# The last normalization of a one-core backbone step: scaling on ScalarE and bias on GpSimd in place of one VectorE operation

## The chip, the cores and the metric

The kernel runs on one core of a Trainium2 chip. The metric is the device time of one execution in microseconds (us), taken as the median of several runs. The engines are called TensorE (PE in the rows; PEld is its weight load), VectorE (DVE), ScalarE (ACT), GpSimd (POOL) and SyncE (SP, whose queue issues most transfers).

## The reference, cut to what matters

One layer of a diffusion backbone over 640 tokens (512 of `x_sample`, 128 of `x_prompt`), D = 1024: a token-mixing part, then 16 routed experts, then a residual and the last layer normalization, whose result is the output.

```python
def layer_norm(x, g=None, b=None):
    mu = jnp.mean(xf, -1, keepdims=True)
    var = jnp.mean(jnp.square(xf - mu), -1, keepdims=True)
    y = (xf - mu) * lax.rsqrt(var + LN_EPS)
    if g is not None:
        y = y * g.astype(jnp.float32) + b.astype(jnp.float32)
...
    u = layer_norm(x) * (1.0 + sc2) + sh2
    x = layer_norm(ALPHA * x + g2 * expert_choice_ffn(u, w_router, w_e_gate, w_e_up, w_e_down), ln2_g, ln2_b)
    return x, s_f, s_b
```

The change is in the last of these calls alone.

## The kernel before, in words

The kernel is written engine by engine: each engine has a function of its own with its instructions in order, and all waits are semaphores set by hand. Nothing is reordered by a scheduler.

Tokens stand in five tiles of 128 (`NT` = 5, tile 4 is the prompt), each 128 partitions by 1024 float32, as `h[:, t, :]` in the SBUF buffer `hbuf`. The experts' loop runs 16 times; in it GpSimd adds each expert's output rows to `y_dram` with two indirect transfers (L1188 and L1191), the last pair of which ends the loop. SyncE waits for all 32 of them (`added`) and reads the five tiles back from `y_dram` into `h` (L396, one semaphore `y_back{t}` each). `y_dram` already holds ALPHA times the residual, so what comes back is the argument of the last normalization.

VectorE then runs the tiles one after another. For tile t it takes the statistics of both halves (L1753), joins them to mean and variance (L1629), subtracts the mean and multiplies by the gain row `ln2row[:, 0, :]` in one pass (L1632, below called the centring), takes the reciprocal of the root that ScalarE has made (L1634; ScalarE's `Sqrt` is L1155), and multiplies by it and adds the bias row `ln2row[:, 1, :]` in another pass (L1755). The centring reads two SBUF tensors, `h` and the gain row in `front`; so does L1755, with the bias row. `settle()` is a wait of VectorE for its own earlier instructions. ScalarE waits for `y` and issues the tile's output (L1157). `V.engine_nop()` is an instruction without work that carries waits and a semaphore. ScalarE and GpSimd have nothing else to compute at this point of the program.

Of the kernel before, what the change touches and what calls it, by code (L numbers as in the profile page):

```python
# [29 lines left out]
ALU = mybir.AluOpType  # L30
ACT = mybir.ActivationFunctionType
AX = mybir.AxisListType.X

P = 128
# [4 lines left out]
NT = TOK // P  # L39
ST = SEQ_S // P  # L40
# [119 lines left out]
def build(nc, T, O):  # L160

    ctx = ExitStack()
    with ctx:
# [5 lines left out]
        def sem(name):  # L169
            if name not in sems:  # L170
                sems[name] = ctx.enter_context(nc.semaphore(name))
            return sems[name]
# [22 lines left out]
        def reg(a, n):  # L195
            return front[:, a:a + n]
# [5 lines left out]
        rstd = stats[:, NT * 14:NT * 15]  # L202
# [25 lines left out]
        h = hbuf[:, :].rearrange("p (t d) -> p t d", t=NT)  # L228
# [70 lines left out]
        ln2row = reg(0, 2048).rearrange("p (j d) -> p j d", j=2)  # L299
# [6 lines left out]
        def slot(s):  # L306
            return ring[:, s * SLOT:(s + 1) * SLOT] if s < 4 else reg(5120 + (s - 4) * SLOT, SLOT)

        def wslot(s, k=KB):
            return slot(s).rearrange("p (k n) -> p k n", k=k)  # L310
# [40 lines left out]
        @block.sync  # L351
        def _(sp):
            sp.dma_start(pk[:, :], T["packed"]).then_inc(sem("loaded"), 16)
            sp.dma_start(feats[0:HY_EMB, 0:TOK], T["const_feats"][0:HY_EMB, 0:TOK]).then_inc(sem("loaded"), 16)
            sp.dma_start(feats[:, TOK:], T["const_feats"][:, TOK:]).then_inc(sem("loaded"), 16)
            sp.dma_start(ck[:, 0:CK_FIRST], T["const_ck"][:, 0:CK_FIRST]).then_inc(sem("loaded"), 16)
            for n, (s, src, before) in enumerate(loads):
                if before:
                    sp.wait_ge(sem(before[0]), before[1])
                dst = slot(s)  # L360
                if src.shape[-1] != SLOT:
                    dst = wslot(s, src.shape[1])
                sp.dma_start(dst, src).then_inc(slot_full[s], 16)
                if n == 4:
                    sp.dma_start(h[:, 0:ST, :], T["x_sample"].rearrange("(t p) d -> p t d", p=P)).then_inc(sem("x_in"), 16)
                    sp.dma_start(h[:, ST, :], T["x_prompt"]).then_inc(sem("x_in"), 16)
                    sp.dma_start(posc, T["pos_col"]).then_inc(sem("x_in"), 16)
                    sp.dma_start(posr, T["pos_row"]).then_inc(sem("x_in"), 16)
                if n == 5:
                    sp.dma_start(ck[:, CK_FIRST:], T["const_ck"][:, CK_FIRST:]).then_inc(sem("loaded_delta"), 16)  # L370
            w_e = [T[w].rearrange("e (k p) n -> p (e k) n", p=P) for w in ("w_e_gate", "w_e_up", "w_e_down")]

            def load(e, s):
                src = w_e[s // 2][:, bass.ds(e * KB + 4 * (s % 2), 4), :]
                sp.dma_start(wslot(s, 4), src).then_inc(slot_full[s], 16)

            for s in range(6):
                sp.wait_ge(sem(last_use[s][0]), last_use[s][1])
                if s == 4:
                    sp.wait_ge(sem("router_mm"), 1)  # L380
                load(0, s)
            sp.wait_ge(sem("u_out"), 16 * NT)
            sp.dma_start(ln2row[:, 0, :], T["ln2_g"].to_broadcast([P, D])).then_inc(sem("ln2_in"), 16)
            sp.dma_start(ln2row[:, 1, :], T["ln2_b"].to_broadcast([P, D])).then_inc(sem("ln2_in"), 16)
            with sp.Fori(1, E) as e:
                for s in range(6):

                    if s < 4:
                        sp.wait_ge(sem("gu_mm"), e * 2 - (1 if s < 2 else 0))
                    else:  # L390
                        sp.wait_ge(sem("down_mm"), e)
                    load(e, s)

            sp.wait_ge(sem("added"), 32 * E)
            for t in range(NT):
                sp.dma_start(h[:, t, :], y_dram[P * t:P * t + P, :]).then_inc(sem(f"y_back{t}"), 16)  # L396

        def spread_gate(pe, mm, which):

            for c in range(2):  # L400
                pe.wait_ge(sem("diag"), 16 * which + KB * (c + 1))
                for k in range(KB):
                    i = mm(bank[SPREAD_BANKS[which][2 * c + k // 4]][:, P * (k % 4):P * (k % 4) + P], ones,
                           diag[:, c, k, :])
                i.then_inc(sem("spread_mm"), 1)
# [495 lines left out]
        def _(act):  # L901
            A = nc.scalar.activation
# [250 lines left out]
            for t in range(NT):  # L1153
                act.wait_ge(sem("moments2"), t + 1)
                A(rstd[:, t:t + 1], mv[:, t, 1:2], ACT.Sqrt, bias=eps_ln).then_inc(sem("root2"), 1)  # L1155
                act.wait_ge(sem("y"), t + 1)
                act.dma_start(O[1][P * t:P * t + P, :] if t < ST else O[0], h[:, t, :]).then_inc(sem("out_done"), 16)  # L1157
            act.wait_ge(sem("out_done"), 16 * (2 + NT))


        @block.gpsimd
        def _(pool):
            for t in range(NT):
                pool.wait_ge(sem("xn2"), t + 1)
                pool.dma_start(u_dram[P * t:P * t + P, :], xn2[:, t, :]).then_inc(sem("u_out"), 16)  # L1165
            pool.wait_ge(sem("u_out"), 16 * NT)

            def gather(n):
                pool.indirect_dma_start(xg[0:CAP, :], None, u_dram,
                                        bass.IndirectOffsetOnAxis(ap=gather_row[0:CAP, n:n + 1], axis=0)).then_inc(sem("gathered"), 16)  # L1170

            pool.wait_ge(sem("gather_row"), 1)
            gather(0)
            for t in range(NT):
                pool.wait_ge(sem("scaled"), t + 1)
                pool.dma_start(y_dram[P * t:P * t + P, :], h[:, t, :]).then_inc(sem("y_start"), 16)
            pool.wait_ge(sem("y_start"), 16 * NT)
            pool.wait_ge(sem("lane_rows"), 2)
            y_halves = y_dram.rearrange("t (j d) -> (t j) d", j=2)
            y_quarters = y_dram.rearrange("t (j d) -> (t j) d", j=4)  # L1180
            for e in range(E):
                pool.wait_ge(sem("xT_mm"), e + 1)
                gather(min(e + 1, E - 1))
                if e:
                    pool.wait_ge(sem("added"), 32 * e)
                    pool.engine_nop().then_inc(sem("ys_free"), 1)
                pool.wait_ge(sem("ys"), e + 2)
                pool.indirect_dma_start(y_halves, bass.IndirectOffsetOnAxis(ap=add_row[:, 0, e:e + 1], axis=0), ys, None,  # L1188
                                        compute_op=ALU.add).then_inc(sem("added"), 16)
                pool.wait_ge(sem("ysc"), e + 2)  # L1190
                pool.indirect_dma_start(y_quarters, bass.IndirectOffsetOnAxis(ap=add_row[:, 1, e:e + 1], axis=0), ysc, None,  # L1191
                                        compute_op=ALU.add).then_inc(sem("added"), 16)


        @block.vector
        def _(dve):
            V = nc.vector
# [312 lines left out]
            for p in range(NT):  # L1510
# [13 lines left out]
                for lev in range(1, LEVELS - 1):  # L1524
# [6 lines left out]
                    for r in range(2):  # L1531
                        t = TILE[r][p]
# [93 lines left out]
            def affine_norm(t, stage, root, nroot, out, rows_in, rows):  # L1626

                bs.settle()
                stage.add(V.bn_aggr(mv[:, t, :], bn[:, t, :]))  # L1629
                stage.settle()  # L1630
                dve.wait_ge(sem(rows_in), 32)
                out.add(V.scalar_tensor_tensor(h[:, t, :], h[:, t, :], mv[:, t, 0:1], rows[:, 0, :], ALU.subtract, ALU.mult))  # L1632
                dve.wait_ge(sem(root), nroot)
                rs.add(V.reciprocal(rstd[:, t:t + 1], rstd[:, t:t + 1]))  # L1634
                rs.settle()
                out.settle()
# [113 lines left out]
            for t in range(NT):  # L1750
                dve.wait_ge(sem(f"y_back{t}"), 16)
                for j in range(2):
                    bs.add(V.bn_stats(bn[:, t, 6 * j:6 * j + 6], h[:, t, 512 * j:512 * j + 512]))  # L1753
                affine_norm(t, m2, "root2", t + 1, s, "ln2_in", ln2row)
                V.scalar_tensor_tensor(h[:, t, :], h[:, t, :], rstd[:, t:t + 1], ln2row[:, 1, :], ALU.mult, ALU.add).then_inc(sem("y"), 1)  # L1755

# [80 lines left out]
```

## Time and profile before

| what | value |
|---|---|
| median of 3 runs | 1540.01 us (1539.88 to 1544.6) |
| the profiled execution's own time | 1536.6 us |
| its span, first to last instruction | 1534.7 us |
| PE / DVE / ACT / POOL busy | 92% / 31% / 16% / 5% |
| experts' loop, from its first gather to its last scatter | about 954.8 to 1505.0 us |
| last normalization, first statistics to last output issue | 1510.75 to 1531.65 us |

The span is taken over instructions; the execution's own time has 1.9 us more around it. Busy shares are averages over stages with different limits: TensorE's 92% comes from the stages ahead of 1500 us, and in the last 27 us it has nothing to do.

### The profile page before, as it was taken

How to read it: one execution, taken by the hardware profiler on the slowest of the kernel's cores; microseconds unless marked ns; L12 is line 12 of the kernel's file. 1: busy time of each engine (PE TensorE's matmuls, PEld its weight loads, DVE VectorE, ACT ScalarE, POOL GpSimd, SP SyncE). 2: the span in 40 equal slices, each digit the busy share in tenths (PEclk: the TensorE clock that was granted, in tenths of full speed). 3: DMA queues.
4: the chain of work that ended last, by engine and by line, in shares of the span. 5: the costliest groups of instructions: out<-in, count | busy, mean ns of one | idle time of the engine just before them, and what ended most of it. 6: DMA issues, size and time to landing. Idle time of an engine off the chain costs nothing.

```text
span 1534.7 us, 24351 instructions
## 1 busy us (share of the span) xinstructions
PE 1414.4 (92%) x10826; PEld 762.0 (50%) x10826; DVE 475.3 (31%) x1079; ACT 239.7 (16%) x463; POOL 71.2 (5%) x63
## 2 busy tenths in 40 slices
PE   4999999998999999999999972999999999999991
PEld 1455554555988885555555431344444443433430
DVE  3412224335566761102102667111111111111115
ACT  3211121313333322100000013000001000000010
POOL 0000000000000000000000000011111111111110
PEclk9999999999999999999999996999999999999996
DMA  9911324312000000423012135799999999999984
GB/s 367 347 66 55 113 106 165 110 55 69 3 2 2 3 3 14 164 110 123 0 56 93 70 146 216 279 360 384 391 393 392 393 393 384 385 393 393 393 335 147
DMA packets 91915, 302.19 MB, mean 197 GB/s; under 512 B 3419, under 2 KB 7515, under 8 KB 90956
## 3 DMA queue, kind: packets, MB, share of 16 engines
q1 hardware_dynamic: 80764, 274.19, 46.4%
q0 software_dynamic: 7680, 17.11, 4.4%
q10 hardware_dynamic: 3408, 9.96, 1.7%
q8 instruction: 50, 0.82, 0.2%
q14 instruction: 13, 0.11, 0.0%
HBM read 283.95 MB, written 17.30 MB: 196 GB/s over the span
## 4 chain that ended last, share of the span: by engine, by line
PE 49%; DMA 14%; DVE 4%; issue 1%; ACT 0%; SPq 0%; POOL 0%; DVEq 0%; POOLq 0%
PE bank L516 48%; DMA ring<-w_e_up_dram 14%; DVE hbuf L1632 1%; DVE misc L1681 0%; DVE front L1486 0%; DVE hbuf L1755 0%; DVE misc L1679 0%; DVE stats L1753 0%; DVE front L1682 0%; PE bank L851 0%; PE bank L544 0%; PE bank L886 0%; DMA front<-u_dram,misc 0%; DMA y_dram<-front,misc 0%; PE bank L457 0%
## 5 line engine op out<-in xcount | busy, mean ns | idle before, releaser
L516 PE MATMUL bank<-front,ring 128*128 128x512 f32 x1768 | 501.3, 444 | 0.9 <-ACT front L934 0.9
L516 PE MATMUL bank<-ring,front 128*32 128x256 f32 (+2 forms) x3296 | 435.6, 462 | 6.5 <-DMA ring<-w_e_up_dram 4.3
L516 PEld LDWEIGHTS bank<-front,ring 128*128 128x128 f32 x1768 | 272.7, 191 | 232.2 <-issue 229.7
L516 PEld LDWEIGHTS bank<-ring,front 128*32 128x32 f32 (+2 forms) x3296 | 175.0, 124 | 265.0 <-issue 214.8
L516 PE MATMUL bank<-front 128*32 128x256 f32 (+3 forms) x2976 | 272.8, 352 | 4.4 <-DVE front L1546 2.4
L516 PEld LDWEIGHTS bank<-front 128*32 128x32 f32 (+3 forms) x2976 | 164.0, 139 | 107.3 <-issue 81.8
L1735 DVE TENSOR_TENSOR front<-bank,front 128x512 f32<-128x512 f32 x16 | 11.1, 692 | 281.0 <-PE bank L516 281.0
L1321 DVE SCALAR_TENSOR_TENSOR front<-bank,pk,front 128x511 f32<-128x511 f32 x64 | 32.2, 545 | 110.2 <-ACT front L954 109.7
L1486 DVE COPY_PREDICATED front<-ck,bank 128x256 f32<-128x256 uint32 (+1 forms) x120 | 52.8, 444 | 24.0 <-PE bank L516 21.7
L1147 ACT ACTIVATE front<-bank 128x512 f32<-128x512 f32 x16 | 9.6, 597 | 279.6 <-PE bank L516 279.6
L516 PE MATMUL bank<-front,misc 64*64 64x64 f32 (+1 forms) x912 | 44.6, 237 | 5.2 <-ACT misc L1069 5.2
L1188 POOL DMA_INDIRECT y_dram<-front,misc x16 | 24.9, 1557 | 441.9 <-DVE front L1744 441.9
L1165 POOL DMA_DIRECT2D u_dram<-front x5 | 2.9, 583 | 912.8 <-DVE front L1615 912.8
L1598 DVE TENSOR_TENSOR front<-bank,front 128x512 f32<-128x512 f32 x8 | 5.5, 692 | 127.0 <-PE bank L516 127.0
L1092 ACT ACTIVATE front<-bank 128x512 f32<-128x512 f32 x20 | 11.9, 597 | 185.8 <-PE bank L516 185.7
L1151 ACT ACTIVATE front<-bank 128x512 f32<-128x512 f32 x16 | 9.6, 597 | 178.6 <-PE bank L886 178.6
L1744 DVE SCALAR_TENSOR_TENSOR front<-bank,misc 128x512 f32<-128x512 f32 x16 | 12.0, 751 | 78.6 <-PE bank L516 78.6
L516 PEld LDWEIGHTS bank<-front,misc 64*64 64x64 f32 (+1 forms) x912 | 32.5, 135 | 5.7 <-ACT misc L1069 5.7
L516 PE MATMUL bank<-misc,front 64*64 64x64 f32 x800 | 33.0, 222 | 2.5 <-DVE front L1477 2.0
L1069 ACT ACTIVATE misc<-bank 128x256 f32<-128x256 f32 (+1 forms) x60 | 23.0, 383 | 77.2 <-PE bank L516 75.3
L953 ACT ACTIVATE front<-bank,pk 128x512 f32<-128x512 f32 x16 | 12.1, 755 | 145.7 <-PE bank L516 145.7
L1321 DVE SCALAR_TENSOR_TENSOR hbuf<-bank,pk,hbuf 128x511 f32<-128x511 f32 (+1 forms) x32 | 16.1, 545 | 60.0 <-ACT hbuf L954 59.8
(237 smaller groups left out, 896.6 us busy)
## 6 DMA issues: line engine op xcount, KB each, us to landing
ring<-w_e_gate_dram SPq DMA_DIRECT2D x32, 2048.0 KB, 19.3
ring<-w_e_up_dram SPq DMA_DIRECT2D x32, 2048.0 KB, 20.2
front<-w_e_down_dram SPq DMA_DIRECT2D x32, 2048.0 KB, 19.8
ring<-w_in_dram SPq DMA_DIRECT2D x11, 2048.0 KB, 9.1
ring<-w_mod_dram SPq DMA_DIRECT2D x10, 2048.0 KB, 11.5
front<-w_mod_dram SPq DMA_DIRECT2D x2, 2048.0 KB, 19.6
ring<-const_dft_f_dram SPq DMA_DIRECT2D x2, 2048.0 KB, 13.6
ring<-w_out_dram SPq DMA_DIRECT2D x2, 2048.0 KB, 7.8
```

The source lines that it names most:

```text
L516: return pe.matmul(out, lhsT, rhs, start=(k == 0), stop=(k == n - 1))
L953: A(d[:, 0:SEQ_S], bank[n % 2][:, :], ACT.Identity, bias=bias, scale=w).then_inc(sem("tap"), 1)
L1069: A(dW[r][z, :, :], bank[4 * r][z, 0:HB * HEADS].rearrange("p (h c) -> p h c", h=HEADS), ACT.Copy) \
L1092: A(dst[:, 0:SEQ_S], bank[n % 2][:, :], f).then_inc(sem("zg"), 1)
L1147: A(sil, bank[0][:, :], ACT.Silu).then_inc(sem("sil"), 1)
L1151: A(hdT.rearrange("p (h j) s -> p h j s", h=2), by_block(6, 0, 64, 4), ACT.Copy).then_inc(sem("hidT"), 1)
L1188: pool.indirect_dma_start(y_halves, bass.IndirectOffsetOnAxis(ap=add_row[:, 0, e:e + 1], axis=0), ys, None, compute_op=ALU.add).then_inc(s ...
L1321: cs_.add(V.scalar_tensor_tensor(out, bank[b][:, o[0] - shift:o[1] - shift], w[:, tap_:tap_ + 1], out, ALU.mult, ALU.add))
L1486: return V.copy_predicated((dMh, dUh)[which][r][part, :, :], m, data)
L1632: out.add(V.scalar_tensor_tensor(h[:, t, :], h[:, t, :], mv[:, t, 0:1], rows[:, 0, :], ALU.subtract, ALU.mult))
L1735: V.tensor_tensor(hd, bank[1][:, :], sil, ALU.mult).then_inc(sem("hid_e"), 1)
L1744: V.scalar_tensor_tensor(ys, bank[7][:, :], aff[:, 0, bass.ds(e, 1)], g2s, ALU.mult, ALU.mult).then_inc(sem("ys"), 1)
```

## The change: what it does

In the last normalization VectorE's second pass (L1755) is replaced by a nop that raises `centred2` when the centring and the reciprocal are through. ScalarE waits for `centred2` and multiplies the tile by `rstd` (an activation `Copy` with a scale). GpSimd waits for that (`scaled2`) and adds the bias row with a `tensor_tensor`, and raises `y`. The outputs are issued by SyncE, behind its read-backs, in place of ScalarE. Everything ahead of the last normalization is as it was.

```diff
             for t in range(NT):
                 sp.dma_start(h[:, t, :], y_dram[P * t:P * t + P, :]).then_inc(sem(f"y_back{t}"), 16)
+            for t in range(NT):
+                sp.wait_ge(sem("y"), t + 1)
+                sp.dma_start(O[1][P * t:P * t + P, :] if t < ST else O[0], h[:, t, :]).then_inc(sem("out_done"), 16)
...
             for t in range(NT):
                 act.wait_ge(sem("moments2"), t + 1)
                 A(rstd[:, t:t + 1], mv[:, t, 1:2], ACT.Sqrt, bias=eps_ln).then_inc(sem("root2"), 1)
-                act.wait_ge(sem("y"), t + 1)
-                act.dma_start(O[1][P * t:P * t + P, :] if t < ST else O[0], h[:, t, :]).then_inc(sem("out_done"), 16)
+                act.wait_ge(sem("centred2"), t + 1)
+                A(h[:, t, :], h[:, t, :], ACT.Copy, scale=rstd[:, t:t + 1]).then_inc(sem("scaled2"), 1)
             act.wait_ge(sem("out_done"), 16 * (2 + NT))
...
+            for t in range(NT):
+                pool.wait_ge(sem("scaled2"), t + 1)
+                nc.gpsimd.tensor_tensor(h[:, t, :], h[:, t, :], ln2row[:, 1, :], ALU.add).then_inc(sem("y"), 1)
...
                 affine_norm(t, m2, "root2", t + 1, s, "ln2_in", ln2row)
-                V.scalar_tensor_tensor(h[:, t, :], h[:, t, :], rstd[:, t:t + 1], ln2row[:, 1, :], ALU.mult, ALU.add).then_inc(sem("y"), 1)
+                V.engine_nop().then_inc(sem("centred2"), 1)
```

The order of VectorE's instructions for the last tile, before (ISA is how a nop is shown; the words in brackets are the semaphores waited for):

```order
L1753 BN_STATS stats<-hbuf 128x6 [waits y_back4]
L1753 BN_STATS stats<-hbuf 128x6
L1629 BN_AGGR stats<-stats 128x2 [waits bn]
L1632 SCALAR_TENSOR_TENSOR hbuf<-hbuf,stats,front 128x1024 [waits ln2_in,moments2]
L1634 RECIPROCAL stats<-stats 128x1 [waits root2]
L1755 SCALAR_TENSOR_TENSOR hbuf<-hbuf,stats,front 128x1024 [waits resid2,rstd]
```

And now (lines are 6 higher in the changed kernel, L1761 is the nop):

```order
L1759 BN_STATS stats<-hbuf 128x6 [waits y_back4]
L1759 BN_STATS stats<-hbuf 128x6
L1635 BN_AGGR stats<-stats 128x2 [waits bn]
L1638 SCALAR_TENSOR_TENSOR hbuf<-hbuf,stats,front 128x1024 [waits ln2_in,moments2]
L1640 RECIPROCAL stats<-stats 128x1 [waits root2]
L1761 ISA [waits resid2,rstd]
```

The 128x1024 pass is gone from VectorE; the nop has its waits, and the next tile's statistics follow it.

GpSimd's last instructions of the changed kernel, from the last pair of indirect transfers on (before, the two transfers were the last):

```order
L1191 DMA y_dram<-front,misc 1312x512 [waits ys]
L1194 DMA y_dram<-front,misc 2624x256 [waits ysc]
L1198 ISA
L1198 TENSOR_TENSOR hbuf<-hbuf,front 128x1024 [waits scaled2] x5
```

Five adds of a whole tile are new, and one ISA instruction without a wait that no line of the source asks for stands ahead of the first: the built program names it a reload of GpSimd's library of functions.

ScalarE's end of the changed kernel, the last two tiles; the one table load of this stage stands, as before, ahead of the first `Sqrt`:

```order
L1158 ACTIVATE stats<-stats,ck 128x1 [waits moments2]
L1160 ACTIVATE hbuf<-hbuf,stats 128x1024 [waits centred2]
L1158 ACTIVATE stats<-stats,ck 128x1 [waits moments2]
L1160 ACTIVATE hbuf<-hbuf,stats 128x1024 [waits centred2]
L163 UNCONDITIONAL_BRANCH [waits out_done]
```

Where an output was issued there stands now a pass over the tile.

## Rows read from the trace of the kernel before

**Rows 1.** The page: span, engines, and the chain that ended last

```profile
span 1534.7 us, 24351 instructions
PE 1414.4 (92%) x10826; PEld 762.0 (50%) x10826; DVE 475.3 (31%) x1079; ACT 239.7 (16%) x463; POOL 71.2 (5%) x63
PE 49%; DMA 14%; DVE 4%; issue 1%; ACT 0%; SPq 0%; POOL 0%; DVEq 0%; POOLq 0%
```

**Rows 2.** Busy time of each engine by stretch, us

```profile
1500.00:1507.00 7.00, 2.49 (x48) 1.23 (x40) 0.48 (x1) 0.00 (x0) 3.10 (x2) 0.90 0.46 56
1507.00:1511.00 4.00, 0.00 (x0) 0.00 (x0) 0.25 (x1) 0.00 (x0) 0.00 (x0) 0.50 0.70 243
1511.00:1532.00 21.00, 0.00 (x0) 0.00 (x0) 20.08 (x30) 1.48 (x5) 0.00 (x0) 0.50 0.44 179
```

Columns: stretch and its length, then busy time and instructions of PE, PEld, DVE, ACT and POOL, granted TensorE clock, DMA share, GB/s.

**Rows 3.** Timeline of the first tile: start, length, engine, line, operation

```profile
1510.75 1.29 DVE L1753 BATCH_NORM_STATS2 stats<-hbuf 128x6 f32<-128x512 f32 x2 [7.60 <-DMA hbuf<-y_dram]
1512.07 0.21 DVE L1629 BATCH_NORM_AGGREGATE stats<-stats 128x2 f32<-128x12 f32 x1
1512.31 0.30 ACT L1155 ACTIVATE stats<-stats,ck 128x1 f32<-128x1 f32 x1 [19.33 <-DVE stats L1629]
1512.31 1.28 DVE L1632 SCALAR_TENSOR_TENSOR hbuf<-hbuf,stats,front 128x1024 f32<-128x1024 f32 x1
1513.52 0.16 DVE L1634 RECIPROCAL stats<-stats 128x1 f32<-128x1 f32 x1
1513.71 1.28 DVE L1755 SCALAR_TENSOR_TENSOR hbuf<-hbuf,stats,front 128x1024 f32<-128x1024 f32 x1
1514.91 1.28 DVE L1753 BATCH_NORM_STATS2 stats<-hbuf 128x6 f32<-128x512 f32 x2
1515.03 0.35 ACTq L1157 DMA_DIRECT2D y_sample_out<-hbuf  x1
...
1516.47 1.29 DVE L1632 SCALAR_TENSOR_TENSOR hbuf<-hbuf,stats,front 128x1024 f32<-128x1024 f32 x1
```

**Rows 4.** Timeline, the end of the last tile

```profile
1530.33 1.29 DVE L1755 SCALAR_TENSOR_TENSOR hbuf<-hbuf,stats,front 128x1024 f32<-128x1024 f32 x1
1531.65 0.34 ACTq L1157 DMA_DIRECT2D y_prompt_out<-hbuf  x1
```

**Rows 5.** ScalarE's pass over a tile of this size (L1143) and a nop

```profile
L1143 ACT ACTIVATE hbuf<-hbuf x5: 1038/1039/1057, 934.4 to 938.2; 128x1024 f32<-128x1024 f32 x5
L1232 DVEq ENGINE_NOP  x2: 14/14/14, 14.7 to 23.2; - x2
```

Columns: count, shortest, median and longest in ns, first and last start.

**Rows 6.** GpSimd, all its groups from 870 us on, and the end of its work

```profile
L1188 POOL DMA_INDIRECT y_dram<-front,misc x16 | 24.9, 1557 | 441.9 <-DVE front L1744 441.9
L1191 POOL DMA_INDIRECT y_dram<-front,misc x16 | 24.7, 1547 | 28.6 <-DVE front L1746 28.6
L1169 POOL DMA_INDIRECT front<-u_dram,misc x17 | 15.8, 928 | 50.1 <-DVE misc L1707 38.6 <-DMA y_dram<-hbuf 6.9 <-issue 4.6
L1165 POOL DMA_DIRECT2D u_dram<-front x5 | 2.9, 583 | 912.8 <-DVE front L1615 912.8
L1176 POOL DMA_DIRECT2D y_dram<-hbuf x5 | 2.7, 539 | 0.0
```

**Rows 7.** Timeline: VectorE's last results of the loop and GpSimd's last transfers

```profile
1499.05 0.75 DVE L1744 SCALAR_TENSOR_TENSOR front<-bank,misc 128x512 f32<-128x512 f32 x1 [4.91 <-PE bank L516]
1500.08 1.55 POOL L1188 DMA_INDIRECT y_dram<-front,misc  x1 [27.89 <-DVE front L1744]
1502.66 0.48 DVE L1746 SCALAR_TENSOR_TENSOR front<-bank,misc 128x256 f32<-128x256 f32 x1 [2.87 <-PE bank L516]
1503.43 1.55 POOL L1191 DMA_INDIRECT y_dram<-front,misc  x1 [1.80 <-DVE front L1746]
1507.23 2.52 SPq L396 DMA_DIRECT2D hbuf<-y_dram  x5
```

**Rows 8.** Transfers: issuing queue, KB each, median us to landing

```profile
hbuf<-y_dram SPq DMA_DIRECT2D x5, 512.0 KB, 5.1
front<-ln_b_dram SPq DMA_DIRECT2D x1, 512.0 KB, 13.0
y_sample_out<-hbuf ACTq DMA_DIRECT2D x4, 512.0 KB, 2.6
y_prompt_out<-hbuf ACTq DMA_DIRECT2D x1, 512.0 KB, 2.6
```

## The prediction, made before the changed kernel was run

> **What bounds the kernel now.** I read the page first [rows 1]: TensorE is busy for 92% of the span, so one would look for the time there. But the change touches only what comes after the experts' loop, so I read the end of the span by stretches [rows 2]: from 1511 to 1532 us VectorE is busy 20.08 of 21.00 us, ScalarE 1.48, GpSimd and TensorE nothing. This stage is bound by VectorE alone. The timeline shows how [rows 3]: a tile is statistics 1.29, joining 0.21, centring 1.28, reciprocal 0.16 (begun before the centring ends), scale and bias 1.28, with 0.02 to 0.03 us between dependent instructions. L1755 starts at 1513.71 for the first tile and at 1530.33 for the last [rows 3, 4], so the period is 16.62 / 4 = 4.155 us. The last output is issued at 1531.65, 0.03 us after the last pass, and what follows (the issue of 0.34 and the landing, 2.6 in all) ends the execution [rows 4, 8]. The stage cannot start earlier: the first statistics at 1510.75 wait for the read-back [rows 3, 7]. So the whole effect of the change is how far it moves the issue at 1531.65.
>
> **What it removes.** Per tile L1755 holds VectorE from 1513.71 until the next statistics start at 1514.91, 1.20 us. The nop in its place costs 0.014 [rows 5] and takes up the same waits, so it goes at 1513.71 for the first tile. VectorE's own period would be 4.155 - 1.20 + 0.014 = 2.97 us.
>
> **What it adds, on the way of each tile.** ScalarE: its wait for VectorE costs 0.02 to 0.03 (joining ends 1512.28, `Sqrt` starts 1512.31 [rows 3]); a pass of a tile takes 1.04 [rows 5], with the same shape, buffer and function, only the scale is a column. The program has one table load in this stage as before, ahead of the first `Sqrt`, so alternating `Sqrt` and `Copy` costs none. ScalarE is in order, but its next `Sqrt` is wanted 1.54 us after the nop, behind a pass that ends at 1.06: no wait. SyncE: it is through with its read-backs at 1507.23 + 2.52 = 1509.75 [rows 7] and idle; I take the same issue and landing as on ScalarE's queue, 0.
>
> GpSimd: its wake-up after VectorE's result is 1500.08 - 1499.80 = 0.28 and 1503.43 - 1503.14 = 0.29 [rows 7]; I take 0.28. Its add of 128x1024 with two SBUF inputs is in no row: all it does in this trace is transfers [rows 6]. From below, VectorE's pass with two SBUF inputs, 1.28 [rows 3]; from above, the two inputs taken one after the other at that rate and 0.1 around it, 2.66. I take two passes at ScalarE's rate, 2 x 1.04 = 2.08, rounded 2.09, since neither end is nearer: no row shows GpSimd reading at VectorE's rate, and none shows it twice as slow. The Trainium skill (GPSIMD Engine Reference, Performance versus the Vector engine) gives 4497 ns for such an add of 2048 columns, which halved is an estimate of 2.25 us; no row here shows it. By it the sum below would be 0.8 us more.
>
> The reload ahead of the first add is in no row either. It stands behind the last transfer, whose instruction ends at 1504.98 [rows 7], and the first add is wanted at 1513.71 + 0.02 + 1.04 + 0.28 = 1515.05: 10.1 us of cover, GpSimd idle. From below it costs 0; from above I take the slowest 512 KB load of SyncE in the rows, 13.0 us [rows 8]. I take it as covered. The Trainium skill (GPSIMD Engine Reference, Instruction dispatch) puts the first call of a freshly loaded function at about 6 us, which is covered; no row shows it.
>
> **The overlap of the add with VectorE.** After the nop of tile t the add can start at 0.02 + 1.04 + 0.28 = 1.34 us. VectorE's centring of tile t+1 would start 0.01 + (1516.47 - 1514.91) = 1.57 us after the nop. Every add so begins 0.23 us ahead of a centring, and both read two SBUF tensors. If they do not disturb each other, all is hidden under a period of 2.97 us. If the centring waits until the add is over, the period is 1.34 + 2.09 + 0.05 (hand-over, my choice, about twice the 0.02 to 0.03 between dependent instructions) + 1.28 + 0.12 (centring's end 1513.59 to 1513.71) = 4.88 us, more than the 4.155 of before.
>
> No row decides between them, since GpSimd reads no SBUF operand for arithmetic in this trace. The Trainium skill (SBUF — State Buffer, Who interferes with whom) states it as a rule: a VectorE instruction with two SBUF inputs and a GpSimd instruction that reads SBUF exclude each other for the whole instruction, and the one that starts first wins. The rule speaks against the change; no run so far shows it.
>
> I forecast the exclusion: two engines that each read two streams of the same memory at once, at a moment fixed anew each tile. The nop of the last tile then goes at 1513.71 + 4 x 4.88 = 1533.23; its add ends at 1533.23 + 1.34 + 2.09 = 1536.66, the output is issued at 1536.69 in place of 1531.65: +5.0 us. Against the profiled execution's own 1536.6 that is 1541.6; the median of the runs shown is 3.4 above that execution, so 1540.0 + 5.0 = **1545.0 us**. With the add at 1.28 the period is 4.07 and the time 1541.0; at 2.66 it is 5.45 and 1547.9. That is this case's own range. A difference of 0.3%, 4.6 us, is about what a measurement of this kernel can tell from none; the case crosses it where the add takes 2.0 us.
>
> **The rivals.**
> *No interference (chance 0.25).* Nop of the last tile at 1513.71 + 4 x 2.97 = 1525.59, add ends at 1525.59 + 1.34 + 2.09 = 1529.02, issue at 1529.05: -2.6 us, 1537.4. For it: the trace shows no port that anyone waits for. Against it: nothing but that both engines have never read at once there. It decides as long as the add with its wake-up stays under 2.97 us. This is the case on the other side, not slower, and it shows why the change cannot gain much: the chain of the last tile becomes longer by 1.06 + 0.28 + 2.09 - 1.28 = 2.15 us, which is taken from the 4 x 1.19 saved.
> *Exclusion, but the centring goes first (0.15).* If GpSimd wakes 0.23 us later than I take (0.51 in place of 0.28) the centring of tile 1 starts first, at 1515.28, and from there four centrings and five adds take turns: 5.12 + 10.45 + 8 x 0.05 = 15.97 us, the output is issued at 1531.28, -0.4 us: 1539.6. For it: the margin is small, and the 0.28 is that of a transfer. Against: both rows agree on it.
> *The reload is not covered (0.10).* With 13.0 us it ends at 1518.0. With exclusion, five adds and three centrings follow: 10.45 + 3.84 + 7 x 0.05 = 14.64, issue at 1532.67: +1.0, 1541.0. It makes the kernel slower by over 0.3% only from 16.6 us on. Without exclusion the adds catch up.
> The forecast, exclusion with the add first, keeps 0.50.
>
> **How the numbers follow.** Of the forecast's 0.50 I give 0.40 to more than 4.6 us, since the time sits just beyond the bound and the unknown add more likely is longer than shorter; 0.03 of the reload's goes there too: slower 0.43. Faster by over 0.3% would need the issue before 1527.0, but with an add of no length the last tile would be out at 1526.96: 0.02, for the scatter of the measurement. The rest, 0.55, is within 0.3%: slower or not, the difference is near what can be told. The range must reach from no interference, 1537.4, to the long add, 1547.9; I give 1536.8 to 1548.0.
>
> **What the changed profile would show.** Right: VectorE's centrings of tiles 1 to 4 start late, or look longer than 1.28, each ending about 1.3 us after an add ends; nops 4.9 apart; ScalarE's passes of 1.04; adds of about 2.1; last issue near 1536.7. Wrong: nops 3.0 apart and last issue near 1529 (no interference); centrings on time and adds waiting, started after their end (the other order); first add later than 1515.3 (reload or a slow wake-up). The sum is mis-sized if the add is not 2.09, by five times the difference.

## The result and the profile after

The changed kernel takes 1546.0 us (median of 11 runs, 1542.83 to 1551.03) against 1539.31 us (11 runs) of the kernel before: ratio 1.005, 95% interval 1.0033 to 1.0066. It is slower, inside the range of 1536.8 to 1548.0, and 1.0 us above the forecast of 1545.0. The difference to before is missed by more than that: it is 6.7 us where +5.0 was forecast, and the kernel before came out 0.7 us lower than the 1540.0 that the forecast was added to.

The timeline of the changed kernel from the last transfers of the experts' loop through the second tile (start, length, engine, line, operation; its L1638 is the centring, L1160 ScalarE's pass, L1198 the add):

```profile
1505.90 1.55 POOL L1191 DMA_INDIRECT y_dram<-front,misc  x1 [27.89 <-DVE front L1750]
1509.24 1.55 POOL L1194 DMA_INDIRECT y_dram<-front,misc  x1 [1.80 <-DVE front L1752]
...
1517.11 1.29 DVE L1759 BATCH_NORM_STATS2 stats<-hbuf 128x6 f32<-128x512 f32 x2 [8.14 <-DMA hbuf<-y_dram]
...
1518.67 1.28 DVE L1638 SCALAR_TENSOR_TENSOR hbuf<-hbuf,stats,front 128x1024 f32<-128x1024 f32 x1
1519.87 0.16 DVE L1640 RECIPROCAL stats<-stats 128x1 f32<-128x1 f32 x1
1520.09 1.29 DVE L1759 BATCH_NORM_STATS2 stats<-hbuf 128x6 f32<-128x512 f32 x2
1520.12 1.15 ACT L1160 ACTIVATE hbuf<-hbuf,stats 128x1024 f32<-128x1024 f32 x1 [1.16 <-DVEq L1761]
1521.35 2.33 POOL L1198 TENSOR_TENSOR hbuf<-hbuf,front 128x1024 f32<-128x1024 f32 x1 [10.56 <-ACT hbuf L1160]
1521.41 0.21 DVE L1635 BATCH_NORM_AGGREGATE stats<-stats 128x2 f32<-128x12 f32 x1
...
1521.66 3.11 DVE L1638 SCALAR_TENSOR_TENSOR hbuf<-hbuf,stats,front 128x1024 f32<-128x1024 f32 x1
1524.69 0.15 DVE L1640 RECIPROCAL stats<-stats 128x1 f32<-128x1 f32 x1
...
1524.93 1.15 ACT L1160 ACTIVATE hbuf<-hbuf,stats 128x1024 f32<-128x1024 f32 x1 [2.98 <-DVEq L1761]
```

Compare this with [rows 3]. The centring of the first tile, with GpSimd idle, takes 1.28 us. That of the second starts at 1521.66, 0.31 us after the add, and takes 3.11 us: it ends at 1524.77, 1.09 after the add's end at 1523.68. A wait of this kind is shown by the profile as the length of the waiting instruction, not as idle time: no row says that VectorE waits for GpSimd. The statistics, which overlap ScalarE's pass and 0.03 us of the add, keep their 1.29.

The end of the last tile:

```profile
1536.08 3.11 DVE L1638 SCALAR_TENSOR_TENSOR hbuf<-hbuf,stats,front 128x1024 f32<-128x1024 f32 x1
1539.11 0.15 DVE L1640 RECIPROCAL stats<-stats 128x1 f32<-128x1 f32 x1
1539.35 1.15 ACT L1160 ACTIVATE hbuf<-hbuf,stats 128x1024 f32<-128x1024 f32 x1 [2.98 <-DVEq L1761]
1540.58 2.34 POOL L1198 TENSOR_TENSOR hbuf<-hbuf,front 128x1024 f32<-128x1024 f32 x1 [2.47 <-ACT hbuf L1160]
1542.94 0.33 SPq L399 DMA_DIRECT2D y_prompt_out<-hbuf  x1
```

This last add has no VectorE instruction beside it and takes 2.34 us, no less than the adds that a centring overlaps (2.33 to 2.34). So the add loses nothing by the overlap, and the centring bears all of it; two engines that share a bandwidth would both be slowed.

From here on each run is described by two numbers. The **window** is from the first statistics to the issue of the last output: 1542.94 - 1517.11 = 25.83 us now, 1531.65 - 1510.75 = 20.90 before [rows 3, 4], so +4.93 (forecast +5.04). The **tail** is from that issue to the end of the span: 1534.7 - 1531.65 = 3.05 before, and 1548.1 - 1542.94 = 5.16 now, +2.11, which the forecast had not.

The two spans differ by 13.4 us, more than 7.04. The other 6.36 lie ahead of the first statistics (1517.11 against 1510.75), and nearly all ahead of 870 us, where both kernels are the same. GpSimd's first transfer there stands at 860.75 us before and at 866.50 now, and the stretches show TensorE's granted clock at 0.98 in one execution and 0.94 in the other (before, then changed; the clock is the third number from the end, and a full clock is 1.00, 2.4 GHz):

```profile
200.00:400.00 200.00, 193.86 (x1095) 110.40 (x1095) 84.26 (x175) 50.56 (x97) 0.00 (x0) 0.98 0.23 82
```

```profile
200.00:400.00 200.00, 195.07 (x953) 110.61 (x953) 81.38 (x168) 47.11 (x84) 0.00 (x0) 0.94 0.22 80
```

That is scatter between executions: the changed kernel run again (below) started its first statistics at 1509.44. By a single span the change cannot be judged, by window and tail it can.

### The profile page after: what moved, and what is told of

Read it like the earlier page. It is cut to its first block, busy times and chain, and to the rows that moved or that the text cites. A ratio compares the mean times of both kernels' runs of the same rounds, so it can differ in the third digit from the quotient of the medians.

```text
span 1548.1 us, 24363 instructions
## 1 busy us (share of the span) xinstructions
PE 1422.4 (92%) x10826; PEld 769.2 (50%) x10826; DVE 476.5 (31%) x1074; ACT 245.5 (16%) x468; POOL 82.9 (5%) x68
## 4 chain that ended last, share of the span: by engine, by line
PE 53%; DMA 11%; DVE 4%; issue 1%; ACT 0%; SPq 0%; POOLq 0%; POOL 0%; DVEq 0%
PE bank L519 51%; DMA ring<-w_e_up_dram 10%; DVE hbuf L1638 1%; PE bank L854 0%; DVE misc L1687 0%; DVE front L1492 0%; DVE misc L1685 0%; DVE front L1688 0%; PE bank L889 0%; PE bank L547 0%; DVE stats L1759 0%; DMA front<-u_dram,misc 0%; DMA hbuf<-y_dram 0%; DMA y_dram<-front,misc 0%; PE bank L460 0%
```

## Experiments

The theory at the start: a VectorE instruction that uses two SBUF inputs and a GpSimd instruction that reads SBUF exclude each other. The main rival: both share a bandwidth, and each is slowed when they overlap.

**SyncE's issue alone.** The kernel before with the outputs issued by SyncE:

```diff
+            for t in range(NT):
+                sp.wait_ge(sem("y"), t + 1)
+                sp.dma_start(O[1][P * t:P * t + P, :] if t < ST else O[0], h[:, t, :]).then_inc(sem("out_done"), 16)
...
-                act.wait_ge(sem("y"), t + 1)
-                act.dma_start(O[1][P * t:P * t + P, :] if t < ST else O[0], h[:, t, :]).then_inc(sem("out_done"), 16)
```

> The kernel before with one part of the change: the outputs issued by SyncE. Measure in all runs: from the first statistics of the last normalization to the issue of the last output (before 20.90 us, changed 25.83). Exclusion theory (a VectorE instruction with two SBUF inputs waits for a GpSimd add that reads SBUF): nothing excludes anything here, 20.9 us. Rival (SyncE's issue or its wait is slow): 0.3 us or more above that.

The window is 1530.67 - 1509.78 = 20.89 us and the tail is 3.0. This part of the change costs nothing.

**The centring goes first.** One more wait, on GpSimd:

```diff
                 pool.wait_ge(sem("scaled2"), t + 1)
+                pool.wait_ge(sem("root2"), min(t + 2, NT))
                 nc.gpsimd.tensor_tensor(h[:, t, :], h[:, t, :], ln2row[:, 1, :], ALU.add).then_inc(sem("y"), 1)
```

> The changed kernel, but GpSimd's add of tile t also waits for ScalarE's root of tile t+1, which comes about 0.3 us after VectorE could begin the centring of t+1. Exclusion theory: the centring goes first, undisturbed at 1.28 us, the add waits for it, and adds and centrings take turns; period about 3.5 to 3.7 us, window about 21.5 us in place of 25.83, though a wait was added. Rival (both engines share bandwidth and each slows the other whenever they overlap): order does not matter, every add still overlaps a centring, and the window stays at 25 us or more.

The timeline of VectorE and GpSimd from the second tile to the fourth (the lines left out hold ScalarE's work and the statistics), and GpSimd's adds as a group (shortest, median, longest in ns):

```profile
1519.92 1.28 DVE L1639 SCALAR_TENSOR_TENSOR hbuf<-hbuf,stats,front 128x1024 f32<-128x1024 f32 x1
1520.36 3.05 POOL L1199 TENSOR_TENSOR hbuf<-hbuf,front 128x1024 f32<-128x1024 f32 x1 [10.36 <-ACT stats L1158]
...
1522.91 1.59 DVE L1639 SCALAR_TENSOR_TENSOR hbuf<-hbuf,stats,front 128x1024 f32<-128x1024 f32 x1
1523.38 3.33 POOL L1199 TENSOR_TENSOR hbuf<-hbuf,front 128x1024 f32<-128x1024 f32 x1
1524.42 0.15 DVE L1641 RECIPROCAL stats<-stats 128x1 f32<-128x1 f32 x1
...
1526.20 1.60 DVE L1639 SCALAR_TENSOR_TENSOR hbuf<-hbuf,stats,front 128x1024 f32<-128x1024 f32 x1
```

```profile
L1199 POOL TENSOR_TENSOR hbuf<-hbuf,front x5: 2331/3321/3327, 1520.4 to 1533.3; 128x1024 f32<-128x1024 f32 x5
```

The window is 1535.61 - 1515.37 = 20.24 us, 5.6 less than in the changed kernel, for a wait added. The centring of the second tile starts first and keeps 1.28 us, and now it is the add that is held up: begun at 1520.36, it takes 3.05. The next centring was expected to be undisturbed too, and is not: it starts at 1522.91, while that add still runs, takes 1.59 and ends at 1524.50, again 1.09 us after the add's end (1523.41). The add behind it starts at 1523.38 and ends at 1526.71, 2.21 us after the centring. So from there on the two take turns: centrings of 1.59 in place of 3.11, adds of 3.32 in place of 2.34, and a period of 1526.20 - 1522.91 = 3.29. Sharing of a bandwidth, which was to keep the window at 25 us or more whatever the order, falls; which one starts first decides who waits. My 21.5 was too high, since an add and a centring in turn take 2.21 + 1.09 = 3.30 us and not 2.34 + 1.28 = 3.62: each ends sooner after the other than its own length.

**One SBUF input in the centring.** It only subtracts the mean (the gain is left out):

```diff
-                affine_norm(t, m2, "root2", t + 1, s, "ln2_in", ln2row)
+                ...
+                s.add(V.tensor_scalar(h[:, t, :], h[:, t, :], mv[:, t, 0:1], None, ALU.subtract))
```

> The changed kernel, but the centring only subtracts the mean and leaves the gain out: one SBUF input, 128x1024, about 0.8 us as the one-input pass of the first normalization. Exclusion of two-input instructions alone: no wait, centring 0.8, the period is set by GpSimd's add, 2.4 to 2.5 us, window about 17.5. If the exclusion also holds for this pass (one input, but running at a doubled rate): period about 1.25 + 2.34 + 0.7 = 4.3 us, window about 23.5. Rival (shared bandwidth): something between, with centrings of 1 to 1.6 us.

```profile
1514.64 2.33 POOL L1198 TENSOR_TENSOR hbuf<-hbuf,front 128x1024 f32<-128x1024 f32 x1 [9.29 <-ACT hbuf L1160]
...
1514.94 2.58 DVE L1764 TENSOR_SCALAR hbuf<-hbuf,stats 128x1024 f32<-128x1024 f32 x1
```

Alone (first tile) this pass takes 0.75 us, against 1.28 with two inputs, which is what was expected of a doubled rate. Under an add it takes 2.58 and ends 0.55 after it. The window is 1534.09 - 1510.93 = 23.16 us, near the 23.5 named for that case. So "two inputs" is not the whole condition. The Trainium skill (SBUF — State Buffer, Who interferes with whom) names both cases, two SBUF inputs and the fast modes in which copies and `tensor_scalar` use a second port; both agree with the runs.

**GpSimd only writes.** A memset of an unused buffer in place of the add (the bias is left out):

```diff
-                nc.gpsimd.tensor_tensor(h[:, t, :], h[:, t, :], ln2row[:, 1, :], ALU.add).then_inc(sem("y"), 1)
+                pool.wait_ge(sem("y"), t)
+                nc.gpsimd.memset(reg(15360, 2048), 0.0).then_inc(sem("y"), 1)
```

> The changed kernel, but GpSimd's add is a memset of 2048 columns of an unused buffer (bias left out): GpSimd writes and reads nothing. Exclusion through the read side: centrings stay at 1.28, nops 2.97 apart. Exclusion through any access: centrings are lengthened until the memset ends, by however long it is beyond 0.3 us. Rival (shared bandwidth): slightly lengthened centrings.

```profile
1521.58 1.80 POOL L1199 MEMSET front<- 128x2048 f32 x1 [9.76 <-ACT hbuf L1160]
...
1521.91 1.28 DVE L1639 SCALAR_TENSOR_TENSOR hbuf<-hbuf,stats,front 128x1024 f32<-128x1024 f32 x1
```

The centring lies wholly under the memset and keeps 1.28. The window is 17.99 us. The two-input pass collides with GpSimd's reads and not with its writes, as the Trainium skill (SBUF — State Buffer, Who interferes with whom) also says.

**GpSimd reads one operand.** It multiplies the tile by 1.0 (the bias is left out):

```diff
-                nc.gpsimd.tensor_tensor(h[:, t, :], h[:, t, :], ln2row[:, 1, :], ALU.add).then_inc(sem("y"), 1)
+                nc.gpsimd.tensor_scalar(h[:, t, :], h[:, t, :], 1.0, None, ALU.mult).then_inc(sem("y"), 1)
```

> The changed kernel, but GpSimd multiplies the tile by 1.0 in place of adding the bias row (bias left out): one SBUF input. If the 2.34 us of the add come from two operands over one read path, this takes about 1.1 to 1.3. Exclusion theory: the centring still waits for it, period about 1.25 + length + 1.1 + 0.12, 3.6 to 3.8 us, window 20 to 21. Rival (an exclusion only between two two-input instructions): centrings 1.28, period 2.97, window about 18.

```profile
1515.04 2.78 POOL L1198 TENSOR_SCALAR hbuf<-hbuf 128x1024 f32<-128x1024 f32 x1 [9.94 <-ACT hbuf L1160]
...
1515.34 1.82 DVE L1638 SCALAR_TENSOR_TENSOR hbuf<-hbuf,stats,front 128x1024 f32<-128x1024 f32 x1
```

A miss in both halves. The pass takes 2.78, not 1.1 to 1.3, although it reads half as much. And the centring is lengthened by only 0.54 and ends at 1517.16, 0.66 us before the GpSimd instruction does. The Trainium skill (SBUF — State Buffer, Who interferes with whom) says that the exclusion is held for the whole instruction; by this row it is not. Why stays open: GpSimd may let go when its reading is over, which fits the memset too, or the two may take turns in smaller pieces; no run tells these apart. The window, 21.07 us, lies close to the expected 20 to 21 by luck: the longer multiplication and the shorter wait cancel.

**The reload of the library.** A single-column add right behind the last transfer, ahead of the other five:

```diff
+            nc.gpsimd.tensor_tensor(misc[:, 2690:2691], C("ident")[:, 0:1], C("ident")[:, 1:2], ALU.add).then_inc(sem("probe"), 1)
             for t in range(NT):
                 pool.wait_ge(sem("scaled2"), t + 1)
```

> The changed kernel with one more GpSimd add of a single column right behind the last indirect transfer, without a wait. Its start shows when the reload is over: between 6 us (the reload's length by the notes) and 10 us after the transfer's instruction ends if the cover theory is right. Rival (the reload costs nothing, or is done at program start): it starts within 0.5 us. Window unchanged, 25.8 us, either way.

```profile
L1196 POOLq MODIFY_POOL_CONFIG  x2: 600/600/600, 1506.7 to 1506.8; - x2
L1196 POOL TENSOR_TENSOR misc<-ck x1: 772/772/772, 1506.8 to 1506.8; 128x1 f32<-128x1 f32 x1
```

The last transfer's instruction is at 1505.76 and takes 1.55; the reload shows as two records of 0.6 us at 1506.7 and the add runs at once, 0.77 long. The probe's add is over at 1507.62, 0.31 us after the transfer's instruction. So the reload costs under 1 us here, and the cover of 10 us was never needed. The 6 us of the Trainium skill (GPSIMD Engine Reference, Instruction dispatch) do not show. The window is 25.83 us, as in the changed kernel.

**The gain in PSUM.** ScalarE copies the gain row into two banks while it is idle; the centring has one SBUF input and one PSUM input. Same arithmetic:

```diff
+            act.wait_ge(sem("xT"), 6 * (E + 1))
+            act.wait_ge(sem("ln2_in"), 32)
+            for j in range(2):
+                A(bank[3 + j][:, :], ln2row[:, 0, 512 * j:512 * j + 512], ACT.Copy).then_inc(sem("gain_psum"), 1)
...
+                    s.add(V.scalar_tensor_tensor(h[:, t, c], h[:, t, c], mv[:, t, 0:1], bank[3 + j][:, :], ALU.subtract, ALU.mult))
```

> The changed kernel, but ScalarE copies the gain row into two PSUM banks in the idle time before the read-back, and the centring reads the tile from SBUF and the gain from PSUM, in two halves. Same arithmetic, same adds by GpSimd. Exclusion theory (two SBUF inputs): centrings of about 0.65 to 0.7 us a half and no wait, nops about 3.0 apart, window about 19 us (changed 25.83, before 20.90): 6 to 7 us faster than the changed kernel, about 2 us faster than before. Rival (a GpSimd add slows VectorE whatever it reads, or the period is set by ScalarE and GpSimd): window stays near 25 us.

```profile
1515.80 1.41 DVE L1770 SCALAR_TENSOR_TENSOR hbuf<-hbuf,stats,bank 128x512 f32<-128x512 f32 x2
...
1518.60 2.34 POOL L1202 TENSOR_TENSOR hbuf<-hbuf,front 128x1024 f32<-128x1024 f32 x1 [9.90 <-ACT hbuf L1164]
...
1518.90 1.41 DVE L1770 SCALAR_TENSOR_TENSOR hbuf<-hbuf,stats,bank 128x512 f32<-128x512 f32 x2
1520.23 0.15 DVE L1772 RECIPROCAL stats<-stats 128x1 f32<-128x1 f32 x1
```

The add is the same, and the centring right under it takes 1.41 in two halves, as it does in the first tile (the line at 1515.80) without an add. The window is 1533.38 - 1514.23 = 19.15 us, 6.7 under the changed kernel and 1.75 under the kernel before. So the interference goes with the second SBUF input. The ratio to before is 1.0001 (0.9985 to 1.0016), where 1.75 us less would be 0.9989. The interval still holds that, but the tail is 5.1 us where it was 3.05, so the gain in the window is lost behind it; what the tail is made of comes below.

**The last tile on VectorE.** This is the kernel with the gain in PSUM, in which the last tile alone is scaled and biased by VectorE in one pass (ScalarE and GpSimd leave that tile out):

```diff
+                if t < NT - 1:
+                    V.engine_nop().then_inc(sem("centred2"), 1)
+                else:
+                    dve.wait_ge(sem("y"), t)
+                    V.scalar_tensor_tensor(h[:, t, :], h[:, t, :], rstd[:, t:t + 1], ln2row[:, 1, :], ALU.mult, ALU.add).then_inc(sem("y"), 1)
```

> The kernel with the gain in PSUM, and the last tile's scale and bias on VectorE in one pass as before, after the fourth add. The chain ScalarE 1.15 and GpSimd 2.34 of the last tile becomes one pass of 1.28. Exclusion theory: window about 19.0 - 2.2 = 16.5 to 17 us, 4 us faster than before. Rival: as for the kernel with the gain in PSUM, the window follows the lengthened centrings, 22 us or more.

The window is 1531.57 - 1514.10 = 17.47 us, 0.5 to 1.0 over the expected: the last pass has two SBUF inputs, so I let it wait for the fourth add, which costs 0.70. The tail is 3.7, and the ratio 0.9981 (0.9968 to 0.9994).

**Both rows in PSUM.** This is the kernel just shown, whose last pass takes the bias row from two more banks, filled by ScalarE in advance, and waits for no add:

```diff
-                    dve.wait_ge(sem("y"), t)
-                    V.scalar_tensor_tensor(h[:, t, :], h[:, t, :], rstd[:, t:t + 1], ln2row[:, 1, :], ALU.mult, ALU.add).then_inc(sem("y"), 1)
+                    dve.wait_ge(sem("bias_psum"), 2)
+                    ...
+                        V.scalar_tensor_tensor(h[:, t, c], h[:, t, c], rstd[:, t:t + 1], bank[6 * j][:, :], ALU.mult, ALU.add).then_inc(sem("y_last"), 1)
```

> The kernel with the gain in PSUM and the last tile on VectorE, now with the bias row in PSUM too for that last pass, so that VectorE has no two-input SBUF instruction left in the stage. In the kernel before it that pass waited 0.70 us for the fourth add. Exclusion theory: the pass starts at once and takes about 1.41 in two halves: window 17.47 - 0.7 + 0.1 = about 16.9 us, 4.0 us under the kernel before (20.90), ratio about 0.9974. Rival (VectorE and GpSimd still meet on the tile buffer): window 17.5.

The window is 1534.75 - 1517.81 = 16.94 us, as expected, but the tail is 4.2: together they are no less than with the bias row in SBUF. The ratio is 0.9985 (0.9969 to 1.0000); its interval still holds the expected 0.9974, which the tail speaks against.

**The changed kernel again, and the centring first, timed.**

> The changed kernel once more, on the same chip as the other two. By the last normalization alone (25.83 against 20.90 us) it is 4.9 us, 0.32%, slower than before. If the 0.5% of the first measurement is right, something outside that stage costs another 2 to 3 us. If it is scatter of the TensorE clock in the stages ahead, this ratio comes nearer to 1.0032.

The window is 25.84 us, the tail 5.1 and the ratio 1.0042 (1.0027 to 1.0058), which holds both 1.0032 (the window alone) and 1.0046 (window and tail), so time alone does not decide.

> The kernel in which GpSimd's add also waits for the next tile's root, now timed. Its window was 20.24 us, 5.6 us under the changed kernel's and 0.7 us under that of before. By that: ratio to before about 0.9996, no difference that can be told, and some 5.6 us faster than the changed kernel.

The window is 20.25 us, the tail 5.1 and the ratio 1.0011 (0.9992 to 1.0030): no difference to before that can be told.

**What ends the span.** The tails are 3.05 or so where GpSimd computes nothing late, and 5.1 to 5.2 where its last add is the last work. The rows that belong to the program's end (L163) show each engine's DRAIN, the instruction that closes its part, with its length in ns and its start in us. GpSimd's comes before its last work is over and lasts beyond it, so what counts is when it ends. Before, then the changed kernel:

```profile
L163 POOLq DRAIN  x1: 6671/6671/6671, 1503.2 to 1503.2; - x1
...
L163 ACTq COMPARE_BRANCH  x1: 38/38/38, 1534.3 to 1534.3; - x1
```

```profile
L163 POOLq DRAIN  x1: 7281/7281/7281, 1540.5 to 1540.5; - x1
...
L163 ACTq COMPARE_BRANCH  x1: 38/38/38, 1545.6 to 1545.6; - x1
```

GpSimd's drain ends at 1509.9 before, 4.9 us after its last transfer's instruction (1504.98 [rows 7]), and nobody waits for it. In the changed kernel it ends at 1540.5 + 7.28 = 1547.8, again 4.9 us after the last add (1542.92), and ScalarE, which waits for the last output, was through at 1545.6. The program ends at 1548.1. The test is the kernel before with one single-column add on GpSimd after the last result:

```diff
+            pool.wait_ge(sem("y"), NT)
+            nc.gpsimd.tensor_tensor(misc[:, 2690:2691], C("ident")[:, 0:1], C("ident")[:, 1:2], ALU.add).then_inc(sem("probe"), 1)
```

> The kernel before with one thing more: after the last tile's result GpSimd does an add of a single column into an unused place. The output is issued at the same moment. Drain theory: at the end of every program each engine drains, and GpSimd's drain ends 4.9 us after its last work (here and in all runs so far); before, that lay at 1509.9, far ahead of the end, and in the changed kernel it lies behind the last transfer and ends the execution. So the window stays 20.9 us, the drain ends about 0.3 to 0.8 + 4.9 us after the last result, and from the issue of the last output to the end it takes about 5.2 to 5.7 us in place of 3.05: 2.2 to 2.7 us slower, ratio about 1.0016. Rival (the 5.2 us at the end of the changed kernel come from the output's own way, through SyncE or through a tile that GpSimd wrote): 3.05 us and no change.

```profile
1533.93 0.34 ACTq L1157 DMA_DIRECT2D y_prompt_out<-hbuf  x1
1533.98 0.19 POOL L1194 TENSOR_TENSOR misc<-ck 128x1 f32<-128x1 f32 x1 [26.59 <-DVE hbuf L1757]
```

```profile
L163 POOLq DRAIN  x1: 5137/5137/5137, 1533.9 to 1533.9; - x1
```

The window is 1533.93 - 1513.03 = 20.90, the output is issued by ScalarE as before, and yet the span ends at 1539.3, a tail of 5.37. The add is over at 1534.17, the drain at 1539.0, 4.9 later. The ratio is 1.0018 (1.0002 to 1.0034) where 1.0016 was expected. The rival, the output's own way, falls.

The tails between, 3.7 and 4.2, have two ends that lie close together. These rows are of the run with the last tile on VectorE, then of that with both rows in PSUM (the third row: KB, and us from issue to landing):

```profile
L163 POOLq DRAIN  x1: 7294/7294/7294, 1527.7 to 1527.7; - x1
L163 ACTq DRAIN  x1: 8/8/8, 1534.9 to 1534.9; - x1
y_prompt_out<-hbuf SPq DMA_DIRECT2D x1, 512.0 KB, 3.1
```

```profile
L163 POOLq DRAIN  x1: 7291/7291/7291, 1531.5 to 1531.5; - x1
L163 ACTq DRAIN  x1: 8/8/8, 1538.6 to 1538.6; - x1
y_prompt_out<-hbuf SPq DMA_DIRECT2D x1, 512.0 KB, 3.7
```

GpSimd's drain ends at 1535.0 and 1538.8, again 4.9 us after its last add, the fourth (1530.12 and 1533.84), and ScalarE, which waits for the last output, is through only 0.1 and 0.2 us earlier. The last output itself lands later than the 2.6 us of the other runs. It is issued 1.4 and 0.9 us after the fourth tile's, where the outputs of the kernel before are 4.16 us apart; that the two transfers hold each other up fits, but no run isolates it. So in these two versions an earlier last output alone would bring next to nothing.

With window and tail the timed ratios are accounted for, each well inside its interval of about 0.0015 either way (difference to before, 20.90 + 3.05 = 23.95 us, over about 1538 us):

| kernel | window + tail, us | against before | by this | measured |
|---|---|---|---|---|
| changed | 25.83 + 5.16 | +7.04 | 1.0046 | 1.0050, again 1.0042 |
| centring first | 20.25 + 5.1 | +1.4 | 1.0009 | 1.0011 |
| gain in PSUM | 19.15 + 5.1 | +0.3 | 1.0002 | 1.0001 |
| last tile on VectorE | 17.47 + 3.7 | -2.8 | 0.9982 | 0.9981 |
| both rows in PSUM | 16.94 + 4.2 | -2.8 | 0.9982 | 0.9985 |
| late GpSimd add | 20.90 + 5.4 | +2.3 | 1.0015 | 1.0018 |

## Why the prediction was right, and where it was off

**What bounds the stage** was right: ahead of the window there is only scatter. That the move of the last issue is the whole effect was not; see the step that failed.

**The exclusion with the add first** was right in kind and order, though no row of before had it: centrings of 3.11, GpSimd 0.31 us ahead (forecast 0.23). The run with the gain in PSUM removes the interference and the run with the extra wait turns it round. The reason given, two engines that each read two streams, is not the condition that the runs show: a pass with one SBUF input that takes 0.75 alone waited as well (2.58), a multiplication on GpSimd that reads one operand still lengthened the centring (1.82), and a pass with one of its two inputs in PSUM waited for nothing (1.41). The rival without interference named 2.6 us less than before; with the gain in PSUM the window was 1.75 less, since the centring in halves takes 1.41 and ScalarE's and GpSimd's passes are longer than I took.

**The period** was forecast as 4.88 and is 4.81 us, with errors that cancel: ScalarE's pass 1.15 and not 1.04 (likely the scale as a column, where [rows 5] had a constant), GpSimd's wake-up 0.08 and not 0.28, the add 2.34 and not 2.09, and the centring ends 1.09 after the add and not 1.28 + 0.05. For the add, the estimate of 2.25 from the Trainium skill (GPSIMD Engine Reference, Performance versus the Vector engine) was nearer than my value from rows. The window rose by 4.93 and not 5.04 because four periods are 0.3 us shorter than forecast, while the last tile's way from the nop to its output is 0.16 longer (pass +0.11, wake-up -0.20, add +0.25).

**SyncE at 0** was right, and so was the reload as covered, with far more cover than it needs.

**The step that failed** is that "what follows (the issue of 0.34 and the landing, 2.6 in all) ends the execution", taken as unchanged. It misses a term of 2.1 us: GpSimd's drain. The runs show it in the term's place: the drain ends 4.9 us after GpSimd's last add, at 1547.8, when ScalarE has been through with the output since 1545.6. With it the sum would have been 1540.0 + 5.0 + 2.1 = 1547.1, and "slower" by over 0.3% the likeliest class rather than the second. It would also have lifted the case without interference to 1539.5 and left it almost no gain. That the forecast of 1545.0 still lies 1.0 us from the measured 1546.0 is partly luck: the kernel before was measured 0.7 us lower than the forecast took it, which hides part of the missing 2.1.

**The other order** as a rival was priced at 0.4 us under before. Its window is 0.65 under, but window and tail together are 1.4 above, by the same drain.

## What to carry to other kernels

Before work is moved to GpSimd beside VectorE, look at what VectorE runs at that moment. Here a pass with two SBUF operands (3.11 us against 1.28) and a one-operand pass of 0.75 us (2.58) waited for GpSimd's reads; with one operand in PSUM the same pass did not (1.41). GpSimd's idle time was not free at the end of the program either: its closing drain ended 4.9 us after its last work. Look at the rows of the program's end, not only at the last transfer. Handing over between engines lengthens the last tile's chain, so the last tile is best left where its chain is shortest: of the versions timed, the two that did so were the only ones that came out faster than the kernel before. With the bias row in SBUF it is 0.19% (0.06 to 0.32), with both rows in PSUM 0.15%, with an interval that reaches no difference.

## What was not expected of the hardware

- GpSimd's drain ends 4.9 us after its last work: after an indirect transfer, an add of 2.34 us, and an add of one column of 0.19 us.
- A GpSimd multiplication of 128x1024 by a constant took 2.77 to 2.78 us, the add of two such operands 2.34.
- A pass that waits for GpSimd ended 1.09 us after it where it takes 1.28 alone, and 0.55 where it takes 0.75. So 0.19 and 0.20 us of the pass are done before the end of GpSimd's record; whether ahead of the wait, or because the wait ends earlier, no run tells.
- ScalarE's `Copy` of 128x1024 took 1.15 us with a column as scale and 1.04 with a constant.
